# Ten places in the weight ring, dense blocks of eight products as two of four, and PSUM banks limited by use, in a hybrid decoder layer

## The diff under test

The ring `rng` gets ten places, and the region that lies behind it moves by 4 KB (`U`). A dense block of eight products becomes two operations of four, so that another TensorE operation can stand between them; both write the same bank, which is held over both. Every PSUM slot gets a class (d dense, s scores, o attention output, q latents), and a class may hold at most `CAPS` banks at a time (before: any bank that was free among the candidates). In `deadlines` a producer that is a DMA is to be ready 6 us plus its transfer before its reader, not 2. The loads `xm` for `outp` no longer wait for the end of the group's convolution, except that the first group's wait for its first convolution block.

```diff
--- before.py
+++ after.py
@@ -42,7 +42,7 @@
 NPAR = 552
 NPK = 64
 
-RING = 8
+RING = 10
 NGU = 7
 NXI = 3
 WDC = (8, 11, 14, 16, 18, 20)
@@ -50,6 +50,8 @@
 OB = range(6)
 DB = range(8)
 NTG = 3
+PIECE = 4
+CAPS = {"d": 8, "s": 3, "o": 2, "q": 4}
 NZ = 3
 ROUNDS = 4
 SLACK = 40.0
@@ -72,10 +74,10 @@
 
 class Slot:
 
-    __slots__ = ("cands", "idx", "n", "left", "first", "ops", "deps")
-
-    def __init__(self, cands, n):
-        self.cands, self.n = cands, n
+    __slots__ = ("cands", "idx", "n", "left", "first", "ops", "deps", "cls")
+
+    def __init__(self, cands, n, cls):
+        self.cands, self.n, self.cls = cands, n, cls
         self.idx = None
         self.left = 0
         self.first = None
@@ -104,8 +106,8 @@
         self.slots = []
         self.key = 0.0
 
-    def slot(self, cands, n=1):
-        sl = Slot(cands, n)
+    def slot(self, cands, n=1, cls="d"):
+        sl = Slot(cands, n, cls)
         self.slots.append(sl)
         return sl
 
@@ -230,7 +232,7 @@
             for q in o.deps + o.extra:
                 if q.eng == "pe":
                     continue
-                v = d - 0.25 - q.cost - q.lat - (2.0 + q.byt / 250e3 if q.sem else 0.0)
+                v = d - 0.25 - q.cost - q.lat - (6.0 + q.byt / 250e3 if q.sem else 0.0)
                 if v < last[q.n]:
                     last[q.n] = v
         return out
@@ -259,6 +261,7 @@
         last = [[] for _ in range(8)]
         import_heap = ev
         n_done = 0
+        held = dict.fromkeys(CAPS, 0)
         while import_heap:
             t, kind, n = _pop(import_heap)
             if kind == 0:
@@ -269,6 +272,7 @@
                 continue
             if kind == 2:
                 sl = self.slots[n]
+                held[sl.cls] -= sl.n
                 for b in range(sl.idx, sl.idx + sl.n):
                     owner[b] = None
                     last[b] = sl.ops
@@ -284,17 +288,18 @@
                 if o.alloc is None:
                     break
                 sl = o.alloc
-                ok = [b for b in sl.cands if all(owner[b + q] is None and b + q not in kept for q in range(sl.n))]
+                ok = [] if held[sl.cls] + sl.n > CAPS[sl.cls] else [b for b in sl.cands if all(owner[b + q] is None and b + q not in kept for q in range(sl.n))]
                 if ok:
                     b = min(ok, key=lambda b: max([q.fin for x in range(sl.n) for q in last[b + x]] or [0.0]))
                     sl.idx = b
+                    held[sl.cls] += sl.n
                     for q in range(sl.n):
                         owner[b + q] = sl
                         o.extra += [x for x in last[b + q] if x not in o.extra]
                     break
                 back.append(it)
                 o = None
-                if sl.n > 1:
+                if sl.n > 1 and held[sl.cls] + sl.n <= CAPS[sl.cls]:
                     kept.update(b + q for b in sl.cands for q in range(sl.n))
             for it in back:
                 _push(ready[e], it)
@@ -681,7 +686,7 @@
             F["d_xr"].append([mk("a", 0, 2048), mk("b", 2048, 4096)])
         return F
 
-    U = 99.75
+    U = 103.75
 
     at(0)
     xin, d_xin = [], []
@@ -1160,8 +1165,8 @@
             st = gi * TPG + tt
             tsl = slice(tt * 128, (tt + 1) * 128)
             sc.key = kb + tt * 10
-            qs, q2 = sc.slot(lat_banks, 2), sc.slot(lat_banks, 2)
-            k_, v_ = sc.slot(DB), sc.slot(DB)
+            qs, q2 = sc.slot(lat_banks, 2, "q"), sc.slot(lat_banks, 2, "q")
+            k_, v_ = sc.slot(DB, 1, "q"), sc.slot(DB, 1, "q")
             A, B = lambda qs=qs: bank(qs), lambda qs=qs: bank(qs, 1)
             dA, dB = qs.deps
             for b_, d_, n0, n1 in ((A, dA, 0, 384), (B, dB, 384, 672)):
@@ -1262,12 +1267,12 @@
         nkt = 4 * qb + 4
         for h in range(NH):
             sc.key = MB + g * 100 - 95 + h
-            ob = sc.slot(OB)
+            ob = sc.slot(OB, cls="o")
             O, dO = lambda ob=ob: bank(ob).rearrange("p (j d) -> p j d", j=4), ob.deps
             for kt in range(nkt):
                 j0 = max(0, kt - 4 * qb)
                 c0, n = j0 * 128, 512 - j0 * 128
-                s_ = sc.slot(SB)
+                s_ = sc.slot(SB, cls="s")
                 i = nxt("pt", 4)
                 op("pe", lambda e, h=h, kt=kt, j0=j0, n=n, s_=s_: e.matmul(
                     bank(s_)[:, 0:n].rearrange("p (a b) -> p a b", b=128), lhsT=KT[kt // 4][0:96, kt % 4, h, :],
@@ -1306,8 +1311,9 @@
         w, dw = wpiece(name)
         b = sc.slot(DB)
         wv = w[:, 0:K * 128].rearrange("p (k m) -> p k m", k=K)
-        op("pe", [lambda e, k=k: e.matmul(bank(b), lhsT=wv[:, k, :], rhs=rhs(k), start=(k == 0), stop=(k == K - 1)) for k in range(K)],
-           c_mm(*[512] * K), [dw, reads], b.deps, after=sc.users(into) + ([then.first] if then else []))
+        for ks in [range(i, min(i + PIECE, K)) for i in range(0, K, PIECE)]:
+            op("pe", [lambda e, k=k: e.matmul(bank(b), lhsT=wv[:, k, :], rhs=rhs(k), start=(k == 0), stop=(k == K - 1)) for k in ks],
+               c_mm(*[512] * len(ks)), [dw, reads], b.deps, after=(sc.users(into) + ([then.first] if then else [])) if ks[0] == 0 else [])
         return b, b.deps
 
     def conv(g):
@@ -1372,7 +1378,7 @@
                 x_, dx = xa[i], d_xa[i]
                 cols = slice(hf * 512, hf * 512 + 512)
                 dma("sp", f"xm{i}", lambda e, t=t, x_=x_, cols=cols: e.dma_start(out=x_[:], in_=x1_d[t * 128:(t + 1) * 128, cols]), 262144,
-                    reads=[d_x1[t]], writes=[dx], after=[marks2[g * 8 + 7]])
+                    reads=[d_x1[t]], writes=[dx], after=[] if g else [marks2[0]])
                 b = sc.slot(DB)
                 for ks in ((0, 1, 2, 3, 4, 5), (6,), (7,)) if hf == 0 else (range(8),):
                     op("pe", [lambda e, k=k, tt=tt, b=b, W=W: e.matmul(
```

## The program it belongs to

```python
x = x + 0.5 * swiglu(rmsnorm(x, ffn1_norm), ffn1_w_gate, ffn1_w_up, ffn1_w_down)   # 1024 -> 2816 -> 1024
h = rmsnorm(x, mix_norm)
proj = h @ w_in                       # q_lat 384, kv_lat 256, k_rope 32, xc, gB, gC 1024 each, gates 2048
# A: latent attention, 8 heads, q and k of 96 (QK-norm, rotary on 32), v of 64, causal, sequence 2048
q = (rmsnorm(q_lat) @ w_uq); k_nope = c_kv @ w_uk; v = c_kv @ w_uv
y_a = causal_block_attention(q, k, v) @ w_proj_attn
# B: gated causal convolution of width 3
u = gC * xc
z = conv_w[0] * up[:, :s] + conv_w[1] * up[:, 1:s + 1] + conv_w[2] * up[:, 2:s + 2]
y_b = (gB * z) @ w_proj_conv
gates = sigmoid(gate_logits + gate_bias)
x = x + (gates[..., :1024] * y_a + gates[..., 1024:] * y_b) @ w_out
x = x + 0.5 * swiglu(rmsnorm(x, ffn2_norm), ffn2_w_gate, ffn2_w_up, ffn2_w_down)
```

## The kernel as it stood

| | before |
|---|---|
| time, median of 3 runs | 3030.39 us (3028.34 to 3069.73) |
| profiled execution: its own time | 3034.47 us |
| profiled execution: span of the slowest core (core 4) | 3032.9 us |
| spans of the eight cores | 3017.7 to 3032.9 us |
| PE (TensorE) busy | 2990.5 us (99%) |
| DVE (VectorE) busy | 982.2 us (32%) |
| ACT (ScalarE) busy | 1004.2 us (33%) |
| POOL (GpSimd) busy | 748.2 us (25%) |
| chain that ended last, PE's share | 95% |
| weight loads into `rng` | 448 of 256 KB, 4.0 us from issue to landing (median) |

### One profiled run, no edit

The page is one execution under the profiler, slowest core; times in us unless marked ns, Lnnn a source line. Parts: engine busy times, 40 slices in busy tenths (PEclk is TensorE's granted clock), DMA queues, the critical chain, the costliest instruction groups (busy, mean ns, idle before and its releaser), DMA issues.

```text
span 3032.9 us, 47191 instructions; the slowest of 8 cores (3017.7 to 3032.9 us)
## 1 busy us (share of the span) xinstructions
PE 2990.5 (99%) x16000; PEld 1416.4 (47%) x16000; DVE 982.2 (32%) x1477; ACT 1004.2 (33%) x1798; POOL 748.2 (25%) x1415
## 2 busy tenths in 40 slices
PE   8999999999999999999999999999999999999999
PEld 3444444444444454544444545454444444444444
DVE  4123133133143544442644535332311111111111
ACT  2122122122124465768536566682210110110110
POOL 2111011111054545453635545421100000000000
PEclk9999999999999999999999999999999999999999
DMA  9967766997736776765896957677783663232212
GB/s 190 160 159 174 184 186 151 166 208 187 140 76 158 167 184 161 173 162 130 189 189 172 205 147 190 164 175 198 152 155 113 135 192 118 77 101 101 76 50 90
DMA packets 365400, 462.95 MB, mean 153 GB/s; under 512 B 218096, under 2 KB 227568, under 8 KB 363760
## 3 DMA queue, kind: packets, MB, share of 16 engines
q1 hardware_dynamic: 327152, 315.94, 41.0%
q0 software_dynamic: 31680, 120.93, 22.0%
q10 hardware_dynamic: 6336, 23.07, 1.9%
HBM read 394.63 MB, written 107.81 MB: 166 GB/s over the span
## 4 chain that ended last, share of the span: by engine, by line
PE 95%; DMA 2%; issue 1%; DVE 1%; ACT 1%; POOL 1%; SPq 1%; DVEq 0%; ACTq 0%; POOLq 0%
PE pb L1061 40%; PE pb L1309 21%; PE pb L1088 20%; PE pb L1272 4%; PE pb L1378 4%; PE pb L1168 2%; PE pb L1285 2%; DMA rng<-w 1%; PE pb L1207 1%; PE pb L1211 1%; ACT pt L1276 0%; DMA xin<-x 0%; SPq L1296 0%; DVE zb L1333 0%; DMA h<-hq 0%
## 5 line engine op out<-in xcount | busy, mean ns | idle before, releaser
L1061 PE MATMUL pb<-hT,gu 128*128 128x512 bf16 x5632 | 1220.0, 379 | 1.6 <-DVE hT L1010 1.6
L1061 PEld LDWEIGHTS pb<-hT,gu 128*128 128x128 bf16 x5632 | 551.2, 98 | 666.7 <-issue 4.0
L1088 PE MATMUL pb<-wd,actT 128*128 128x512 bf16 x2816 | 609.9, 379 | 0.0
L1065 ACT ACTIVATE sg<-pb 128x512 f32<-128x512 f32 x352 | 210.1, 597 | 1205.9 <-PE pb L1061 1203.1
L1309 PE MATMUL pb<-hM,rng 128*128 128x512 bf16 x2560 | 586.8, 380 | 4.8 <-DMA rng<-w 3.6
L1067 DVE TENSOR_TENSOR actT<-sg,pb 128x512 bf16<-128x512 f32 x352 | 242.0, 688 | 929.3 <-PE pb L1061 921.4
L1088 PEld LDWEIGHTS pb<-wd,actT 128*128 128x128 bf16 x2816 | 275.6, 98 | 331.6
L1276 ACT ACTIVATE pt<-pb,negM,rK 128x512 bf16<-128x512 f32 (+3 forms) x640 | 410.2, 714 | 60.5 <-PE pb L1272 47.5
L1309 PEld LDWEIGHTS pb<-hM,rng 128*128 128x128 bf16 x2560 | 248.7, 98 | 292.1 <-issue 9.8
L1048 POOL DMA_DIRECT2D gu<-w x88 | 46.7, 531 | 659.1 <-PE pb L1061 575.5
L1092 DVE SCALAR_TENSOR_TENSOR xr<-pb,xr 128x512 f32<-128x512 f32 x128 | 88.4, 691 | 370.0 <-PE pb L1088 366.0
(11 more groups left out here) (111 smaller groups left out, 1798.5 us busy)
## 6 DMA issues: line engine op xcount, KB each, us to landing
rng<-w SPq DMA_DIRECT2D x448, 256.0 KB, 4.0
gu<-ws POOLq DMA_DIRECT2D x88, 512.0 KB, 7.7
gu<-w POOLq DMA_DIRECT2D x88, 512.0 KB, 4.3
xr<-x SPq DMA_DIRECT2D x67, 512.0 KB, 5.1
w<-gu ACTq DMA_DIRECT2D x44, 512.0 KB, 5.0
w<-ws POOLq DMA_DIRECT2D x32, 522.0 KB, 21.8
x<-xr SPq DMA_DIRECT2D x32, 512.0 KB, 4.2
xm<-x SPq DMA_DIRECT2D x64, 256.0 KB, 6.3
```

The source lines that it names most:

```text
L1061: op("pe", [lambda e, k=k, a=a, b=b, i=i, sl=sl: e.matmul(bank(b), lhsT=gu[i][:, a, k, :], rhs=hT[sl][:, k, :], start=(k == 0), stop=(k == ...
L1065: op("act", lambda e, q=q, bg=bg: e.activation(out=sg[q][:], in_=bank(bg), func=AF.Silu), c_act(512), bg.deps, [d_sg[q]])
L1088: op("pe", [lambda e, k=k, b=b, hf=hf, j=j, u=u: e.matmul(bank(b), lhsT=actT[:, j, k, u * 128:(u + 1) * 128], rhs=wd[:, k, hf * 512:(hf + ...
```

## Measured

Run time stayed within half a per cent, down by 0.24%.

The changed kernel takes 3022.32 us (median of 11 runs) against 3030.10 us for the kernel before on the same chip; the ratio is 0.9976 with a 95% interval of 0.9968 to 0.9985, that is 7.3 us less (0.0024 x 3030).

What follows compares the result with a forecast made beforehand. TensorE was taken to bound the kernel, busy 2990.5 of 3032.9 us. Removing 16 us (about 8 ring loads, 3 to 5 clock, perhaps 5 small waits) and adding 2 gave 14 us off: 3016 us, 8 in 10 between 2999 and 3034.

Steps and rivals of the forecast that it cites:

- TensorE bounds it, no product goes, only its waits can be won: Whole kernel: TensorE busy 2990.5 of 3032.9 us, same products reordered; only 42.4 us of waiting and lost clock can be won.
- 14 us off the time: Whole kernel: 16 us of waits and lowered clock removed, 2 us of new waits added, sum 14 us.
- Late ring loads: 8 us of 9.6 us removed: Mixer: four TensorE waits for late ring loads, 9.6 us; two more places and 6 us lead remove about 8.
- 3 to 5 us of lowered clock: Clock lost after waits, as 0.83 over 20 us around the longest ring wait: 3 to 5 us won back.
- Perhaps 5 us of small waits of the attention, less 2 us of new ones: Attention: scores and v products between block halves save perhaps 5 us; finer interleave and three score banks add 2 us.
- The other side: Caps and halved blocks miss modelled times; TensorE waits 0.1 us at some 300 of 640 score steps: 3045 us; no separate chance.
- the fastest core's 3017.7 us: Spread of cores before: core 2 at clock 1.000 took 3017.7 us, core 4 at 0.998 3032.9 us; taken as support for 3016.

## Review

### Why the forecast came out right in sign and about twice too large

**The main cause.** The kernel is faster because the new fixed order of TensorE lets it wait less: as a mean of the eight cores its listed waits fall from 33.2 to 26.5 us, 6.7 us, of which the waits for ring loads (weight pieces) are 3.0 us and the wait of the merge for `cvT` 2.2 us. Its busy time falls by another 2.3 us (2987.6 to 2985.3 us, means of six cores with full records); 0.6 us of that is clock, the rest are stalls between products that are too short to show as idle time (some 13 us of them before, 11 after). The two profiled executions are 9.1 us apart as a mean of the cores; over many executions the mean span of a core falls by 7.6 us, from 3023.2 to 3015.6 us.

No part that was run by itself makes that order. With the load part alone (ten places, the lead of 6 us, the early `xm` loads) the mean span was 3024.2 us, with the caps alone 3026.4 us, and with the load part and the halved blocks but no caps 3024.4 us; the halves alone were not run. Taken back one at a time from the changed kernel, the caps cost 8.8 us, the lead of 6 us 5.6 us, the halves 3.7 us; that is more than the 7.6 us in all, so the parts work on each other and their shares do not add up. Among these kernels the caps decide: without them the load part and the halves give nothing, with them the load part takes 7.1 us from the 3026.4 us, the halves take 6.2 us, and both take 10.8 us.

**"TensorE bounds it, no product goes, only its waits can be won."** Right. The chain stays on TensorE (95% to 97%), and a block cut in two costs nothing: between 930 and 2140 us the switches among dense products, scores and v products rise from 1031 before to 1419 after, and TensorE's busy time does not rise. With only the blocks whole again there are 1008 switches, and its busy time is 2986.1 us against 2985.3 us.

**"14 us off the time."** The waits and the clock were read in one execution of 3034.47 us and taken off the median of 3030.39 us. From the slowest core before to the slowest after, the two profiled executions are 11.5 us apart (3032.9 to 3021.4 us): ring waits 9.6 to 3.4 us, lowered clock 5.1 to 1.7 us, all other waits 29.0 to 26.8 us. So for the execution that was read the sum was not far off; but that execution lay 4.1 us above the median, and the medians differ by 7.8 us only.

**"Late ring loads: 8 us of 9.6 us removed."** This is the term that was mis-sized most. The 9.6 us stood in the profile of the slowest core, which is the slowest because its loads came late: its ring waits and its lowered clock are 13.7 us more than those of the fastest core, of 15.2 us between the two. Over the eight cores the ring waits were 1.0 to 9.6 us, mean 4.4, and they fell to 1.4. So 3.0 us as a mean and 6.2 us on the slowest core, not 8. And it was the wrong term to lean on: with the load part alone the ring waits were 0.4 us at no gain, and with only the lead put back to 2 us they were zero on all cores while the kernel lost 5.6 of its 7.6 us (about half of the gain by the ratios to the kernel before, 0.9989 against 0.9976).

**"3 to 5 us of lowered clock."** Right for the slowest core (5.1 to 1.7 us), mis-sized for the rest: as a mean of six cores it was 1.4 us before and is 0.8 us after.

**"Perhaps 5 us of small waits of the attention, less 2 us of new ones."** The net 3 us has nearly the right size (all waits but the ring's fall by 3.7 us), but other waits than the named ones made it. The waits for ACT fall only from 5.2 to 4.8 us; 2.2 us come from the wait of the merge for `cvT`. At the end of the first sequence, where ACT is busy 50 of 60 us, core 3's idle time falls from 5.1 to 2.7 us.

**The other side, "an order whose modelled times are missed, 3045 us".** It did not come with all parts together. A small form of it came with the caps alone: 22 waits of scores for ACT on core 3, 5.6 us in all, and 1.0018 times the time before.

**Why the slowest core did not reach what the best core had before.** The forecast took the fastest core's 3017.7 us as a sign of what is left when loads are on time. After, the cores run from 3011.8 to 3021.4 us: the mean moved, and the spread narrowed (15.2 to 9.6 us here, about 10 to 7 us as a mean of many executions) but stayed. At the change of sequence the DMA is still full (shares of 1.0 to 1.1 between 1540 and 1580 us), and what suffers is another transfer. The chain ahead of the 3.1 us wait on the slowest core, core 0 after, in order of time (start us, us, what), and the granted clock around it (length, busy us of PE, PEld, DVE, ACT, POOL, clock, DMA share, GB/s):

```profile
1544.47 13.21 DMA h<-hq
...
1558.48 0.71 ACT SQ L1220
...
1559.28 0.97 DVE qg L1222
1560.25 0.24 issue
1560.49 1.59 PE pb L1173 x7
```

```profile
1550.00:1560.00 10.00, 7.39 (x36) 3.33 (x34) 4.36 (x6) 3.93 (x10) 2.21 (x8) 1.00 1.13 231
1560.00:1570.00 10.00, 9.51 (x42) 4.78 (x43) 9.55 (x15) 3.71 (x10) 8.57 (x10) 0.83 1.00 201
```

A store of `hq` takes 13.2 us to land (5.3 us is the median of these stores on this core); ACT cannot write `hq` again until then, its square of the q products comes after that in its fixed list, and only when that and DVE's product behind it are done is the PSUM bank free that TensorE needs. The clock in the next ten microseconds is 0.83. Of the 8.7 us by which core 0 is behind core 7, this wait and its clock make 4.8 us and ring waits 2.2 us. The kernel before lost its 3.6 us at about the same place, by a ring load, and on that core the store took 14.8 us. After, core 1 has the same wait (3.8 us, its store 13.3 us) and core 3 a short one (0.8 us, store 11.2 us); the five others, with median landings of 4.4 to 7.0 us there, have none.

**What stays open.** Every kernel here is one fixed order, and none was run with the same parts in another order: how far a new order moves the time by chance is not known, and a share of a few us need not belong to the part that was changed. Which of the DMA producers profits from the longer lead is open too: not the ring loads, whose waits are zero with a lead of 2 us when there are ten places, but the transposes and the `xm` and `hM` loads were not tried apart. Places and early `xm` loads were tried only together with the lead or with it taken away. The halves' own share is between nothing and 4 us.

### What to carry to other kernels

Before a wait is priced, read it on all cores: the slowest core's own profile shows the unlucky value (9.6 us here, where the mean was 4.4). Take what is won off the time of the execution in which it was read, and not off the median of others (here 4.1 us lower). Where a fixed order is worked out ahead, a wait that is taken away is only won if the order can use it; here removing nearly all ring waits (to 0.4 us) gave nothing until the banks were shared out as well, so changes to such a scheduler should be tried together and taken back one at a time. When a cure moves a wait, follow the chain to the transfer: at a stretch with a full DMA the lateness stays and picks another victim.

### What the hardware showed that was not expected

The clock fell without a long wait. With only the load part of the change (ten places, the lead of 6 us, the early `xm` loads), core 1's listed waits from 1400 to 1430 us are for ACT, at most 1.2 us each:

```profile
PE pb L1272 <- ACT pt L1276: 3.1, 7, 1.2
PE pb L1378 <- ACT pt L1276: 0.3, 1, 0.3
PE pb L1309 <- ACT pt L1276: 0.2, 1, 0.2
```

TensorE was busy for 8.6 to 8.9 us of every ten there, and from 1420 us the clock was 0.63 and then 0.85, that is, part of the time on the lower of its two levels (1.2 of 2.4 GHz). Core 0 lost it there too (0.73 and 0.76). Cores 2 and 3 of the same execution kept it at 1.00, with more such waits and more idle time; this is core 2 (length, busy us of PE, PEld, DVE, ACT, POOL, clock, DMA share, GB/s):

```profile
1420.00:1430.00 10.00, 6.87 (x64) 3.79 (x64) 1.50 (x2) 10.00 (x17) 2.18 (x5) 1.00 0.72 150
```

With the caps alone the stretch from 1380 to 1440 us shows 0.96 on core 3. So many short waits can cost clock, as single waits of 3 to 4 us did elsewhere (0.83 over 20 us on core 4 of the kernel before, around a wait of 3.6 us); neither the longest wait nor the sum of the idle time says when, and what does is not shown. The Trainium skill, "TensorE: Matmul & The Clock Gate", section "A second HAM failure mode: psum-queue depth-cycling", tells of a kernel in which short idle times between groups of matmuls were frequent enough for the clock to swing between its two levels; the trace of core 1 agrees with that, at 5.2 us of lost clock, and those of cores 2 and 3 show that such idle times can also leave it alone.
